# Two-layer Mamba-2 / sliding-window attention trunk: new order of the opening's transfers, splits and dt work, and a later transposition in the MLP

### Which function is being tuned?

```python
def _mamba2_mixer(h, w_in, conv_w, conv_b, dt_bias, A_log, D_skip, norm_w, w_out):
    zxbcdt = h @ w_in                                  # 2048 -> z 4096, xs 4096, B 1024, C 1024, dt 64
    z, xbc, dt_raw = ...
    xbc = silu(causal_conv(xbc, conv_w) + conv_b)      # width 4
    dt = softplus(dt_raw + dt_bias)
    A = -exp(A_log)
    y = _ssd_chunked_scan(xs, dt, A, Bm, Cm)           # 2 chunks of 128 tokens; cumsum of dt*A
    y = rms_norm_by_group((y + D_skip * xs) * silu(z)) * norm_w
    return y @ w_out

def _sqrelu_mlp(h, w1, w2):                            # 2048 -> 8192 -> 2048
    return square(relu(h @ w1)) @ w2

for layer in (0, 1):
    h = layernorm(ALPHA * h + mixer(h))                # SSD mixer in layer 0, attention in layer 1
    h = layernorm(ALPHA * h + _sqrelu_mlp(h))
```

### What was edited?

The order of the first transfers, the split of the first chunk, the places of the dt work, of the vector transposes and of x's transposes in the first group, and the place of `f_transposes(1)` in both MLPs are other.

```diff
 SyncE, load_first_group
                 load_x(0)
-                load_x(1)
                 for k, args in enumerate(group_chunks(0, first=True)):
                     load(*args)
                     if k == 0:
+                        load_x(1)
                         load_x(2)
+                    if k == 1:
                         load_x(3)
-                    if k == RAW - 1:
+                        e.wait_ge(x_in[2], C.now(x_in[2]))
+                    if k == 2 * RAW - 1:
                         e.dma_start(kst[:, K_TRI:], t["consts"][:, K_TRI:])...
 TensorE, row_tile(..., first=False)
                 for h in range(2):
-                    s = chunk()
+                    if first and h == 0:
+                        s = 0
+                        e.wait_ge(first_split, C.next(first_split))
+                    else:
+                        s = chunk()
                     for k in range(8):
                         kt = 8 * h + k
+                        if first and kt == 4:
+                            s = chunk()
 TensorE, start
             x_transposes(0)
-            x_transposes(1)
 TensorE, first_group
-                row_tile(0, actA, ready={0: 2, 4: 2, 8: 2, 12: 2},
-                         inside={2: lambda: x_transposes(2), 5: lambda: x_transposes(3)})
+                row_tile(0, actA, ready={0: 2, 4: 2, 8: 2, 12: 2}, first=True,
+                         inside={1: lambda: x_transposes(1), 4: lambda: x_transposes(2), 8: lambda: x_transposes(3)})
                 C.n[xT_ready] += 6
+                row_tile(1, actA)
                 vector_transposes()
-                row_tile(1, actA)
                 row_tile(4, actA)
-                row_tile(0, actA)
-                dt_transposes()
-                row_tile(1, actA)
-                row_tile(0, actA)
-                dt_sums()
-                row_tile(1, actA)
-                column_block(2, actA, after={3: [cs_transposes]})
+                for i in range(4):
+                    row_tile(i % 2, actA)
+                column_block(2, actA, after={0: [dt_transposes], 4: [dt_sums], 6: [cs_transposes]})
 TensorE, first_mlp_slab
-                    if i == 4:
+                    if i == 5:
                         f_transposes(1)
-                slab(actB, ready={c: 2 for c in (0, 2, 3, 4, 5, 6, 7)})
+                slab(actB, ready={0: 3, 2: 1, **{c: 2 for c in range(3, 8)}})
 ScalarE
+            def split_first_chunk():
+                e.wait_ge(loaded[0], C.next(loaded[0]))
+                e.activation(whi[:, 0, 0:BLK], raw[:, 0, 0:BLK], ACT.Copy).then_inc(first_hi_done, ...)
+                e.activation(whi[:, 0, BLK:CH], raw[:, 0, BLK:CH], ACT.Copy).then_inc(w_hi_done, ...)
             x_hi(0)
+            split_first_chunk()
             x_hi(1)
+            x_hi(2)
             split_weights()
-            x_hi(2)
             x_hi(3)
-            for _ in range(LEAD - 1):
+            for _ in range(LEAD - 2):
                 split_weights()
 ScalarE, first_group: constants_out from after cross(0) to after tanh(2); dt_exp from after tanh(2)
   to after tanh(5); dt_decays and dt_cs2 behind it, with four steps between
 ScalarE and VectorE, first MLP slab
-                    if first and i == 10:
+                    if first and i == 12:
                         ftok_hi(1)      # VectorE: ftok_lo(1)
 VectorE, start: the same order as on ScalarE, with
+            def split_first_chunk():
+                for cols, hi_done, split in ((slice(0, BLK), first_hi_done, first_split), (slice(BLK, CH), w_hi_done, w_split)):
+                    e.wait_ge(hi_done, C.next(hi_done))
+                    e.tensor_tensor(wlo[:, 0, cols], raw[:, 0, cols], whi[:, 0, cols].bitcast(F32), ALU.subtract)...
 VectorE, first_group
                 step()
                 step()
+                step()
                 vectors_out()
                 e.tensor_copy(cwg[:, 0, :], cw[:, 0:30])...
-                step()
                 conv(0, 0)
                 step()
-                rotations_out()
 ...
                 step()
-                softplus()
                 step()
                 silu(2, 0)
                 conv(3, 0)
 ...
                 step()
-                dt_sums()
                 step()
                 silu(4, 0)
                 conv(5, 0)
-                for _ in range(7):
+                step()
+                softplus()
+                for _ in range(4):
                     step()
+                dt_sums()
+                rotations_out()
+                step()
+                step()
 GpSimd, before its transfers of the small vectors
+            e.wait_ge(x_in[2], C.next(x_in[2]))
             for dst, src in ((vst[0:48, 0:4, :], t["conv_w"]...
```

More of the change, by code:

```diff
@@ L132, in build @@
     w_used = nc.alloc_semaphore("w_used")
+    first_hi_done = nc.alloc_semaphore("first_hi_done")
+    first_split = nc.alloc_semaphore("first_split")
     act_hi_done = nc.alloc_semaphore("act_hi_done")
@@ L425, in chunk, with row_tile @@
                 return s
-            def row_tile(b, act, ready={}, inside={}):
+            def row_tile(b, act, ready={}, inside={}, first=False):
                 if 0 in ready:
@@ L862, in x_hi @@
                     hi(actA[:, 4 * g:4 * g + 4, 0, h * P:(h + 1) * P], tiles(b))
+            def split_first_chunk():
+                e.wait_ge(loaded[0], C.next(loaded[0]))
+                e.activation(whi[:, 0, 0:BLK], raw[:, 0, 0:BLK], ACT.Copy).then_inc(first_hi_done, C.up(first_hi_done))
+                e.activation(whi[:, 0, BLK:CH], raw[:, 0, BLK:CH], ACT.Copy).then_inc(w_hi_done, C.up(w_hi_done))
             x_hi(0)
+            split_first_chunk()
             x_hi(1)
+            x_hi(2)
             split_weights()
-            x_hi(2)
             x_hi(3)
-            for _ in range(LEAD - 1):
+            for _ in range(LEAD - 2):
                 split_weights()
@@ L954, in first_group @@
                 cross(0)
-                constants_out()
                 step()
@@ L968, in first_group @@
                 tanh(2)
-                dt_exp()
+                constants_out()
                 step()
@@ L977, in first_group @@
                 tanh(4)
-                C.n[full[4]] += 1
-                dt_decays()
                 step()
@@ L983, in first_group @@
                 tanh(5)
+                dt_exp()
                 for _ in range(4):
                     step()
+                C.n[full[4]] += 1
+                dt_decays()
+                step()
                 dt_cs2()
-                for _ in range(2):
-                    step()
+                step()
             def group():
@@ L1281, in _ @@
             e.memset(xpad[:, :, 0:3], 0.0)
+            def split_first_chunk():
+                for cols, hi_done, split in ((slice(0, BLK), first_hi_done, first_split), (slice(BLK, CH), w_hi_done, w_split)):
+                    e.wait_ge(hi_done, C.next(hi_done))
+                    e.tensor_tensor(wlo[:, 0, cols], raw[:, 0, cols], whi[:, 0, cols].bitcast(F32), ALU.subtract).then_inc(
+                        split, C.up(split))
             x_lo(0)
+            split_first_chunk()
             x_lo(1)
+            x_lo(2)
             split_weights()
-            x_lo(2)
             x_lo(3)
-            for _ in range(LEAD - 1):
+            for _ in range(LEAD - 2):
                 split_weights()
```

### What did one profiled run look like?

The page is one execution under the profiler, slowest core; times in us unless marked ns, Lnnn a source line. Parts: engine busy times, 40 slices in busy tenths (PEclk is TensorE's granted clock), DMA queues, the critical chain, the costliest instruction groups (busy, mean ns, idle before and its releaser), DMA issues.

```text
span 2490.2 us, 33976 instructions
## 1 busy us (share of the span) xinstructions
PE 2445.7 (98%) x12490; PEld 2070.6 (83%) x12490; DVE 1600.6 (64%) x2144; ACT 1126.7 (45%) x1574; POOL 44.8 (2%) x75
## 2 busy tenths in 40 slices
PE   6999999999999999999999999999999999999998
PEld 5888888887888888888888888888888888888886
DVE  6777777776558656546556568555785565654655
ACT  4444444444436434434444454454553443443442
POOL 1000000000000000000000000000000000000000
PEclk8999999999999999999999999999999999999999
DMA  7555555544647656556566546235575655656653
GB/s 216 169 162 160 161 160 150 157 149 162 224 157 226 223 192 187 193 182 199 192 189 187 190 147 220 103 106 187 162 232 193 188 192 190 187 191 194 187 192 112
DMA packets 486487, 446.28 MB, mean 179 GB/s; under 512 B 13616, under 2 KB 359904, under 8 KB 485072
## 3 DMA queue, kind: packets, MB, share of 16 engines
q1 hardware_dynamic: 484608, 433.61, 55.9%
q0 software_dynamic: 1744, 10.81, 1.2%
HBM read 442.26 MB, written 2.10 MB: 178 GB/s over the span
## 4 chain that ended last, share of the span: by engine, by line
PE 91%; DVE 5%; ACT 2%; DMA 1%; issue 1%; POOL 0%; SPq 0%; DVEq 0%; ACTq 0%; POOLq 0%
PE ps L441 25%; PE ps L459 15%; PE ps L461 15%; PE ps L460 15%; PE ps L443 12%; DVE wlo L1251 2%; PE ps L512 2%; PE ps L596 1%; PE ps L493 1%; PE ps L491 1%; PE ps L492 1%; ACT whi L838 1%; PE ps L751 1%; PE ps L731 1%; DMA xin<-in_x 1%
## 5 line engine op out<-in xcount | busy, mean ns | idle before, releaser
L1251 DVE TENSOR_TENSOR wlo<-raw,whi 128x1024 fp32r<-128x1024 f32 x818 | 997.1, 1224 | 614.4 <-ACT whi L838 604.5
L838 ACT ACTIVATE whi<-raw 128x1024 fp32r<-128x1024 f32 x818 | 860.9, 1057 | 749.9 <-PE ps L461 484.7
L441 PE MATMUL ps<-actA,whi 128*128 128x512 f32 x2704 | 961.5, 400 | 6.5 <-DVE wlo L1251 5.2
L443 PE MATMUL ps<-actA,wlo 128*128 128x256 f32 x2704 | 758.1, 280 | 0.0
L441 PEld LDWEIGHTS ps<-actA,whi 128*128 128x128 f32 x2704 | 510.2, 189 | 131.0 <-issue 7.3
L443 PEld LDWEIGHTS ps<-actA,wlo 128*128 128x128 f32 x2704 | 512.5, 190 | 2.1 <-issue 1.7
L459 PE MATMUL ps<-whi,actB 128*128 128x512 f32 x1056 | 412.6, 391 | 0.0
L461 PE MATMUL ps<-whi,actB 128*128 128x512 f32 x1056 | 411.0, 389 | 0.0
L460 PE MATMUL ps<-wlo,actB 128*128 128x512 f32 x1056 | 410.9, 389 | 0.0
L461 PEld LDWEIGHTS ps<-whi,actB 128*128 128x128 f32 x1056 | 198.2, 188 | 41.4
L459 PEld LDWEIGHTS ps<-whi,actB 128*128 128x128 f32 x1056 | 198.3, 188 | 41.0
(11 more groups left out here) (220 smaller groups left out, 1813.0 us busy)
## 6 DMA issues: line engine op xcount, KB each, us to landing
raw<-in_mlp_w SPq DMA_DIRECT2D x512, 512.0 KB, 4.0
raw<-in_a_w_in SPq DMA_DIRECT2D x162, 512.0 KB, 4.0
raw<-in_a_w_out SPq DMA_DIRECT2D x64, 512.0 KB, 4.2
raw<-in_b_w_q SPq DMA_DIRECT2D x32, 512.0 KB, 4.5
raw<-in_b_w_o SPq DMA_DIRECT2D x32, 512.0 KB, 3.6
raw<-in_kv_w SPq DMA_DIRECT2D x16, 512.0 KB, 3.5
gb<-in_ln_g POOLq DMA_DIRECT2D x4, 1024.0 KB, 7.3
gb<-in_ln_b POOLq DMA_DIRECT2D x4, 1024.0 KB, 9.7
```

Of the source, the lines that this page charges most:

```text
L441: e.matmul(ps[:, b, :].rearrange("p (a n) -> p a n", a=2), whi[:, s, w], act[:, kt, :, :], start=(kt == 0), stop=False)
L443: last = e.matmul(ps[:, b, T:2 * T], wlo[:, s, w], act[:, kt, 0, :], start=False, stop=(kt == KT - 1))
L838: e.activation(whi[:, s, :], raw[:, r, :], ACT.Copy).then_inc(w_hi_done, C.up(w_hi_done))
L1251: e.tensor_tensor(wlo[:, s, :], raw[:, r, :], whi[:, s, :].bitcast(F32), ALU.subtract).then_inc(w_split, C.up(w_split))
```

### What were the times without the change?

| | |
|---|---|
| median of 3 runs | 2491.5 us (2491.36 to 2493.8) |
| the profiled execution, its own time | 2492.02 us |
| its span | 2490.2 us |
| TensorE busy | 2445.7 us (98%) |
| VectorE busy | 1600.6 us (64%) |
| ScalarE busy | 1126.7 us (45%) |
| weight splits on VectorE (L1251) | 818, 997.1 us, mean 1224 ns |
| weight splits on ScalarE (L838) | 818, 860.9 us, mean 1057 ns |
| HBM read | 442.26 MB, 178 GB/s with the writes |
| mean granted TensorE clock | 0.995 |

### What was expected?

TensorE, busy 2445.7 of 2490.2 us, was taken to bound the kernel, leaving only idle stretches and slow clock to win. 9.5 - 2.5 + 3 + 3.9 = 13.9 us off 2491.5 gave 2477.6, said as 2478 us, range 2472 to 2485.

### Faster or slower?

The edit hardly moved the run time (-0.41%).

The kernel after takes 2481.88 us (median of 6 runs, 2480.24 to 2483.25), against 2491.88 us (6 runs) for the kernel before beside it: 10.0 us less, a ratio of 0.9959 with a 95% interval of 0.9947 to 0.9971.

A forecast was written before the change was run, and what follows sets the result against it.

The forecast's parts named there:

- the sum: Whole kernel: 9.5 - 2.5 + 3 + 3.9 = 13.9 us gained, from 2491.5 to 2477.6 us.
- its size of the dt part: First group, dt work moved into the z block: 9.5 us go, less 2.5 us charged for a new wait.
- The dt wait: TensorE's 6.9 us wait for VectorE's dt sum goes, with 2.6 us of slow clock behind it: 9.5 us.
- low clock: Tile after the dt wait: half speed up to about 57 us, its 5.3 us of products losing 2.6 us.
- The new waits behind VectorE: One tile later TensorE waits for bank 0, emptied in the third convolution behind the dt sum: 2.5 us charged.
- the way to a slower kernel: Softplus chain in four z chunks holds TensorE and next group's weight splits over 13.9 us: about 2497 us, slower chance 0.02.
- The opening: Kernel start: first product at about 10.2 us instead of 12.80, second chunk split earlier, second tile 3 us earlier net.
- The MLP: Both waits for the squared second half, 3.9 us together, vanish as the transposition moves behind another 5.6 us tile.

### Why the range held and the sum was 4 us too large

The kernel became 10.0 us faster (2491.88 to 2481.88 us, ratio 0.9959, 0.9947 to 0.9971); forecast were 13.9 us and 2478 us, with a range of 2472 to 2485. The main cause of the gain is that the dt work (transposition, softplus, running sum) no longer stands between the row tiles of the first group, where TensorE waited 6.9 us for it, but in the z block, the eight chunks behind them: with that work put back between the tiles and the rest of the change kept, the kernel took 2487.26 us, only 3.6 us less than the kernel before beside it (2490.82 us). The second cause is the later transposition in the MLP, 3.9 us by itself. These two parts with the old opening (transfers, first splits and transposes as in the kernel before) took 2481.86 us, where the whole change beside it took 2482.64 us and the kernel before 2491.28 us. The new order of transfers, splits and transposes brought nothing. Two steps of the forecast missed, its 3 us for the opening and its size of the dt part; that the time fell into the range is owed to the range's width of 13 us and not to the sum.

**The dt wait.** The forecast took 6.9 us of waiting and 2.6 us of low clock behind it off. Both are gone: the wait was 6.87 us, and the tile behind it, from 52.58 to 60.13 us in the kernel before, lasted 1.9 us longer than the 5.66 us of a tile at full clock. So 8.8 us in that execution, and the low clock was 0.7 us over-charged. In another execution with the same opening and the same place of dt (the MLP part alone) it was 7.4 us, 5.85 of waiting and 1.5 of low clock.

**The new waits behind VectorE.** The forecast charged 2.5 us, because VectorE was 8 to 9 tenths busy there and would free PSUM bank 0, which the sixth row tile needs, only behind the dt sum. Measured were 1.70 us ahead of the sixth tile, 0.43 us ahead of the seventh and 0.26 us for the softplus in the z block, 2.4 us in all. What the forecast put at nothing is the low clock behind a new wait: with the dt part moved and the old opening kept, the waits ahead of the sixth tile were 1.98 and 2.19 us (two kernels, with and without the MLP part), the clock fell behind both, and the sixth tile took 1.5 us longer, 3.5 and 3.7 us in all. So the dt part was sized at 7.0 us net, and by the traces it is worth 4.3 us (below). The softplus fits into four z chunks, so the way to a slower kernel did not open.

**The opening.** This step failed outright. The forecast said that the first product at about 10.2 us and the earlier second chunk would bring 3 us net. The head start came about (first product 12.80 to 10.83 us, third tile 33.56 to 30.26 us, 3.3 us), but TensorE gave it back where it needs banks from VectorE. In this execution that was at the fourth tile, which takes the bank of the first: 1.77 us of waiting until VectorE's first convolution freed it, then five steps of a product pair at a granted clock of 0.50, which with the steps around them made the tile 1.5 us longer (37.94 to 45.06 us, against 5.66 us). That is 3.2 us against 3.3. In a second execution of the same kernel the clock stayed at 1.00, and waits for banks took the time instead (2.20, 0.56, 2.23 and 0.53 us ahead of the fourth to the seventh tile); group 1 started at 87.77 us there and at 88.12 us here. So the low clock was not what lost the head start: the banks come free when VectorE's chain frees them. The forecast had named VectorE as late and charged it once, at the sixth tile, but let TensorE keep the head start ahead of it; both are the same lateness. The chain starts with the first convolution, at 35.83 to 38.11 us in four executions with the old opening and at 36.77 to 37.46 us in three with the new one, so the opening moved TensorE and not the chain. With the dt work put back between the tiles, the rest of the change took 2487.26 us, against 2486.92 us for the MLP part alone and 2490.82 us for the kernel before: the new opening is worth nothing there either.

The Trainium skill, in Perfetto Trace Analysis, section Optimization Strategies, says that while the matmul engine idles for others one should optimize the engines that block it; the runs agree: with 2 us of vector work taken off VectorE's chain, ahead of its first convolution, the convolution moved from 37.13 to 35.07 us and the fourth tile's wait of 1.77 us went, while moving only TensorE's start moved the next group's start by nothing (87.73 and 87.77 us). The time of the whole kernel shows no difference clear of noise there (2480.42 against 2481.88 us, 5 and 6 runs). The Trainium skill, in Perfetto Trace Analysis, section Matmuls, says that independent groups of matmuls should rotate through different PSUM banks so that emptying one overlaps the next group's products; here the row tiles do rotate, and the trace shows the limit of it, four bank waits of 5.5 us together in one execution, where the engine that empties is itself behind.

**The MLP.** Forecast 3.9 us, measured 3.9 us with this part alone (2486.92 against 2490.82 us, ratio 0.9982, 0.9973 to 0.9991). The waits went and no new one came: the transposition had one more tile of 5.7 us to hide behind. In the profiled execution of the kernel before, a stretch at the low clock behind the first of the two waits cost some 1.5 us more; another execution with the same wait did not have it.

**The sum.** The profiled executions can be split at VectorE's first convolution and at the start of group 1:

| kernel | first convolution | start of group 1 | between the two | from group 1 to the end |
|---|---|---|---|---|
| before | 38.11 us | 93.95 us | 55.8 us | 2396.3 us |
| MLP part alone | 37.03 us | 92.50 us | 55.5 us | 2391.3 us |
| whole, dt put back | 37.46 us | 93.02 us | 55.6 us | 2392.5 us |
| dt part alone | 35.83 us | 87.40 us | 51.6 us | 2396.1 us |
| dt and MLP parts, old opening | 36.23 us | 87.73 us | 51.5 us | 2392.2 us |
| whole, vectors earlier | 35.07 us | 86.38 us | 51.3 us | 2393.4 us |
| whole (first, second profile) | 37.13, 36.77 us | 88.12, 87.77 us | 51.0, 51.0 us | 2393.3, 2393.3 us |

From the first convolution to group 1 it is 55.5 to 55.8 us with dt between the row tiles and 51.0 to 51.6 us with dt in the z block, whichever the opening: that is the dt part, 4.3 us between the means. The last column falls with the MLP part, by 2.7 to 5.0 us. By the traces the sum is thus 4.3 for dt, nothing for the opening, 3.9 for the MLP and up to 1.5 for the low clock behind its first wait, 8.2 to 9.7 us. The two profiled executions of before and after are 8.8 us apart, the medians 10.0 us (7.2 to 13.2 by the interval).

The first convolution itself follows the weight chunks. In the four executions with the old opening it stands 4.3 to 4.4 us behind the last split that VectorE makes before its vector work, and ScalarE's half of that split began, each time as soon as the chunk had landed, at 32.69 us in the kernel before, 31.61 us with the MLP part, 30.41 us with the dt part and 30.74 us with both.

What stays open is the size of the dt part by the medians: alone it lowered the median by 3.2 us (ratio 0.9989, 0.9980 to 0.9998), while on top of the MLP part it brought 2490.82 - 2486.92 = 3.9 us up to 2491.28 - 2481.86 = 9.4 us, 5.5 us for dt. So it is worth 3 to 6 us, and taken alone it is not shown to be the larger of the two parts; the runs of one kernel spread over 3 to 9 us, and the interval does not allow more. Why the chunks land up to 2.3 us apart in executions with one order of transfers was not followed up. Nor was it tried whether the chain runs faster when ScalarE does its `tanh` behind the next weight split instead of ahead of it; it waits 3.9 us for that `tanh`'s operand, and VectorE then 1.4 us for the split.

### What carries over to other kernels?

Before a head start on the bounding engine is counted, find the engine that empties its buffers and read when that one's chain starts and at what pace it runs: here, with two PSUM banks in rotation, a head start of 3.3 us was worth nothing, because the second engine did not gain it too. Move work whose result is wanted late to where the bounding engine has other work that does not wait for it: this brought the gain. It was not that VectorE has more room there: in the kernel after it is busy 14.6 of the 16 us from 64 to 80 us, in the block behind the row tiles, as much as among them (8.1 and 8.4 of 10 us). And look for helper work that can run in an idle gap: 2 us of small operations moved ahead of two weight splits started the chain 2 us earlier, though the median does not show it.

### What was not expected of the hardware?

The clock's fall behind a short wait was not the same from run to run. In one profile of the kernel after, products slowed, and the granted clock read 0.50, about 0.4 us into the tile behind a wait of 1.77 us; in a second profile of the same kernel it stayed at 1.00 behind waits of 2.20 and 2.23 us. With the vectors evacuated earlier it fell behind a wait of 2.23 us, and with the dt part alone behind one of 1.98 us. Windows of the second profile of the kernel after, in the stretch where the first has 0.50:

```profile
38.00:40.00 2.00, 2.00 (x13) 1.76 (x12) 1.93 (x4) 0.76 (x2) 0.00 (x0) 1.00 0.07 22
```

Where it falls the tile takes about 1.5 us longer; the start of group 1 was not later for it (88.12 us with the fall, 87.77 us without it), since what the low clock did not take went into waits for banks. The Trainium skill, in TensorE: Matmul & The Clock Gate, section What's actually happening, says that the clock is set by how busy TensorE has been recently, half rate when idle and full rate when busy; the trace agrees as to the two levels (0.50 and 1.00, a pair of products in 0.64 and 0.35 us). Also, at the very start the clock row is no guide: in the kernel after it reads 1.00 from 11 to 14 us, and yet a row of eight transposes took 1.91 us at 11.61 us and 1.07 us at 15.05 us.
